# Grouped attention: row sums from a column of ones, and the scaling of the product on ScalarE

## What was changed

The values of the two heads get two more columns each (`HDS = 66`): ones in the high half, zeros in the low half, written once per layer by GpSimd. The product takes 65 columns, the last of which is the row sum. The grouped exponential no longer accumulates; VectorE takes the reciprocal of the sums from PSUM after the product; ScalarE scales each head into `mix` in an instruction of its own. The scale of the values, which was part of VectorE's scaling, is applied where `mix` has been transposed (`mixT_high`, `mixT_low`).

```diff
+HDS = HD + 2
-            kv_hi = sb("kv_hi", [P, T, P], F16, attn)
-            kv_lo = sb("kv_lo", [P, T, P], F16, attn)
+            kv_hi = sb("kv_hi", [P, T, 2 * HDS], F16, attn)
+            kv_lo = sb("kv_lo", [P, T, 2 * HDS], F16, attn)
...
+                pool.memset(kv_hi_heads[:, :, :, HD:HDS], 1.0).then_inc(ones_ready.sem, 1)
+                pool.memset(kv_lo_heads[:, :, :, HD:HDS], 0.0).then_inc(ones_ready.sem, 1)
...
+                if e < GROUPED:
+                    act.activation(prob[:, b, h, 0:S], bank[:, 2 * b + h, 0:S], ACT.Exp,
+                                   bias=neg_max[:, b, h:h + 1]).then_inc(exp_done.sem, 1)
+                    return
                 act.activation(prob[:, b, h, 0:S], bank[:, 2 * b + h, 0:S], ACT.Exp, bias=neg_max[:, b, h:h + 1],
                                accum_out=row_sum[:, t, h:h + 1]).then_inc(exp_done.sem, 1)
...
-                               ACT.Copy, scale=1.0 if gqa else sub_gain[:, :]).then_inc(mixT_hi_done.sem, 1)
+                               ACT.Copy, scale=kv_unit[:, :] if gqa else sub_gain[:, :]).then_inc(mixT_hi_done.sem, 1)
...
                 for h in range(2):
                     exp(l, e + 1, (t + 1) % T, h)
                 probT_high(l, e, t, 1)
+                if e:
+                    take_product(l, e - 1, (t - 1) % T)
...
+            def take_product(l, e, t):
+
+                act.wait_ge(inv_done.sem, inv_done.at(l, e))
+                act.activation(mix[:, t, 0:HD], bank[:, BANK_O + t % 2, 0:HD], ACT.Copy,
+                               scale=inv_sum[:, t, 0:1]).then_inc(mix_gqa.sem, 1)
+                act.activation(mix[:, t, HD:P], bank[:, BANK_O + t % 2, HDS:HDS + HD], ACT.Copy,
+                               scale=inv_sum[:, t, 1:2]).then_inc(mix_second.sem, 1)
...
-            def take_product(l, e, t):
-
-                dve.wait_ge(inv_done.sem, inv_done.at(l, e))
+            def grouped_sums(l, e, t):
+
+                o = BANK_O + t % 2
                 dve.wait_ge(o_done.sem, o_done.at(l, e))
-                dve.scalar_tensor_tensor(mix[:, t, :].rearrange("p (h d) -> p h d", d=HD),
-                                         bank[:, BANK_O + t % 2, 0:P].rearrange("p (h d) -> p h d", d=HD),
-                                         kv_out[:, :], spread(inv_sum[:, t, :], 2, HD), ALU.mult,
-                                         ALU.mult).then_inc(mix_gqa.sem, 1)
+                dve.reciprocal(inv_sum[:, t, :], bank[:, o, 0:2 * HDS].rearrange(
+                    "p (h d) -> p h d", d=HDS)[:, :, HD]).then_inc(inv_done.sem, 1)
...
                 row_max(l, e + 2, (t + 2) % T)
-                inverse_sums(l, e, t)
                 if e:
-                    take_product(l, e - 1, (t - 1) % T)
+                    grouped_sums(l, e - 1, (t - 1) % T)
...
-                last = product(t, bank[:, BANK_O + t % 2, h * HD:(h + 1) * HD], h, p // 2 * HD, HD, True)
+                last = product(t, bank[:, BANK_O + t % 2, h * HDS:h * HDS + HD + 1], h, p // 2 * HDS, HD + 1, True)
```

More of the change, by code:

```diff
@@ L334, in build @@
             kv_scale = sb("kv_scale", [P, 1], F32, attn)
-            kv_out = sb("kv_out", [P, 1], F32, attn)
             with ExitStack() as probing:
@@ L342, in build @@
             mix = sb("mix", [P, T, P], F32, attn)
+        kv_hi_heads = kv_hi[:, :, :].rearrange("p t (h d) -> p t h d", d=HDS)
+        kv_lo_heads = kv_lo[:, :, :].rearrange("p t (h d) -> p t h d", d=HDS)
         lam_in = qkT[:, 0, 0:4 * L * HD].rearrange("p (i l d) -> p i l d", i=4, l=L)
@@ L485, in build @@
         kv_back = Signal("kv_back", 0)
-        kv_step = Signal("kv_step", 4)
+        kv_step = Signal("kv_step", 3)
         kv_scaled = Signal("kv_scaled", 1)
@@ L506, in build @@
         mix_gqa = Signal("mix_gqa", 4 * T, credit=2)
+        mix_second = Signal("mix_second", 4 * T, credit=2)
+        ones_ready = Signal("ones_ready", 2)
         o_taken = Signal("o_taken", 4 * T, credit=1)
@@ L1140, in mixT_high @@
                 act.activation(one(hT_hi[:, at(p), t0 * P:(t0 + n) * P]), bank[:, mix_bank(e), 0:n * P],
-                               ACT.Copy, scale=1.0 if gqa else sub_gain[:, :]).then_inc(mixT_hi_done.sem, 1)
+                               ACT.Copy, scale=kv_unit[:, :] if gqa else sub_gain[:, :]).then_inc(mixT_hi_done.sem, 1)
             def values_high(l):
                 act.wait_ge(kv_scaled.sem, kv_scaled.at(l, 0))
-                act.activation(kv_hi[:, :, :], v[:, :, 0:P], ACT.Copy,
+                act.activation(kv_hi_heads[:, :, :, 0:HD], v[:, :, 0:P].rearrange("p t (h d) -> p t h d", d=HD), ACT.Copy,
                                scale=kv_scale[:, :]).then_inc(kv_hi_done.sem, 1)
@@ L1237, in _ @@
                     exp(l, GROUPED + 1, 1, h)
+                take_product(l, GROUPED - 1, T - 1)
                 for e in range(GROUPED, STEPS):
@@ L1624, in values_scale @@
                 dve.wait_ge(kv_step.sem, kv_step.at(l, 2))
-                dve.tensor_scalar(kv_out[:, :], kv_unit[:, :], 1 / P_SCALE, None, ALU.mult).then_inc(kv_step.sem, 1)
                 dve.reciprocal(kv_scale[:, :], kv_unit[:, :]).then_inc(kv_scaled.sem, 1)
-                dve.wait_ge(kv_step.sem, kv_step.at(l, 3))
             def values_low(l):
                 dve.wait_ge(kv_hi_done.sem, kv_hi_done.at(l, 0))
-                dve.scalar_tensor_tensor(kv_lo[:, :, :], v[:, :, 0:P], kv_scale[:, :], kv_hi[:, :, :], ALU.mult,
+                dve.scalar_tensor_tensor(kv_lo_heads[:, :, :, 0:HD], v[:, :, 0:P].rearrange("p t (h d) -> p t h d", d=HD),
+                                         kv_scale[:, :], kv_hi_heads[:, :, :, 0:HD], ALU.mult,
                                          ALU.subtract).then_inc(kv_lo_done.sem, 1)
@@ L1648, in mixT_low @@
                 dst, hi = one(hT_lo[:, at(p), cols]), one(hT_hi[:, at(p), cols]).bitcast(F32)
[L1649 to L1654, removed]
-            def take_product(l, e, t):
-                dve.wait_ge(inv_done.sem, inv_done.at(l, e))
+                dve.scalar_tensor_tensor(dst, bank[:, mix_bank(e), 0:n * P], kv_unit[:, :] if gqa else sub_gain[:, :],
+                                         hi, ALU.mult, ALU.subtract).then_inc(mixT_lo_done.sem, 1)
+            def grouped_sums(l, e, t):
+                o = BANK_O + t % 2
                 dve.wait_ge(o_done.sem, o_done.at(l, e))
-                dve.scalar_tensor_tensor(mix[:, t, :].rearrange("p (h d) -> p h d", d=HD),
-                                         bank[:, BANK_O + t % 2, 0:P].rearrange("p (h d) -> p h d", d=HD),
-                                         kv_out[:, :], spread(inv_sum[:, t, :], 2, HD), ALU.mult,
-                                         ALU.mult).then_inc(mix_gqa.sem, 1)
+                dve.reciprocal(inv_sum[:, t, :], bank[:, o, 0:2 * HDS].rearrange(
+                    "p (h d) -> p h d", d=HDS)[:, :, HD]).then_inc(inv_done.sem, 1)
             def grouped_step(l, e):
@@ L1755, in _ @@
             dve.sem_inc(mix_gqa.sem, 2)
+            dve.sem_inc(mix_second.sem, 2)
             dve.sem_inc(o_taken.sem, 1)
@@ L1806, in _ @@
                 probT_low(l, GROUPED - 1, T - 1, 1)
-                take_product(l, GROUPED - 1, T - 1)
+                grouped_sums(l, GROUPED - 1, T - 1)
                 second_map_in(l, 4, 0)
@@ L2022, in transpose_mix @@
                     pe.wait_ge(mix_gqa.sem, mix_gqa.at(l, p * T + (t0 + n - 1)))
+                    pe.wait_ge(mix_second.sem, mix_second.at(l, p * T + (t0 + n - 1)))
                     if e:
@@ L2060, in grouped_product @@
                     pe.wait_ge(mix_gqa.sem, mix_gqa.at(l, e - 2))
+                    pe.wait_ge(mix_second.sem, mix_second.at(l, e - 2))
                     if mixed_at(e):
@@ L2089, in diff_product @@
                     pe.wait_ge(mix_gqa.sem, mix_gqa.at(l, 4 * T - 1))
+                    pe.wait_ge(mix_second.sem, mix_second.at(l, 4 * T - 1))
                 pe.wait_ge(o_taken.sem, o_taken.at(l, e - GROUPED - 1))
@@ L2205, in _ @@
                 pe.wait_ge(kv_lo_done.sem, kv_lo_done.at(l, 0))
+                pe.wait_ge(ones_ready.sem, ones_ready.at(l, 1))
                 for e in range(GROUPED):
```

## The computation

```python
s = jnp.einsum('bqkgd,bskd->bkgqs', qb, k).astype(jnp.float32) * scale
p = jax.nn.softmax(s, axis=-1).astype(v.dtype)
return jnp.einsum('bkgqs,bskd->bqkgd', p, v)
```

## Baseline

| what | before |
|---|---|
| median time | 1761.21 us |
| the profiled execution: own time / span | 1761.92 / 1759.9 us |
| TensorE (PE) busy | 1690.6 us, 96% of the span |
| VectorE (DVE) busy | 1299.0 us, 74% |
| ScalarE (ACT) busy | 797.4 us, 45% |
| GpSimd (POOL) busy | 361.4 us, 21% |
| mean granted TensorE clock | 0.997 |

### One profiled run, no edit

How to read it: one execution, slowest core, us unless ns; L and a number is a source line. 1 busy time by engine, 2 the same in 40 slices (tenths; PEclk the granted TensorE clock), 3 DMA queues, 4 the chain that set the end, 5 groups by cost and what they waited for, 6 DMA issues and landing times. The chain is left out here.

```text
span 1759.9 us, 26876 instructions
## 1 busy us (share of the span) xinstructions
PE 1690.6 (96%) x10160; PEld 1235.3 (70%) x10160; DVE 1299.0 (74%) x2098; ACT 797.4 (45%) x1702; POOL 361.4 (21%) x526
## 2 busy tenths in 40 slices
PE   7999999999999999999999999999899999999998
PEld 6787667776676757676787876777666757575756
DVE  5688798777777767766557769986877777777564
ACT  4223776545434343334332338764545252525252
POOL 4412436440010101000024114463400101010001
PEclk9999999999999999999999999999999999999999
DMA  6373000202242424222134620002022424242222
GB/s 196 109 174 125 14 14 25 73 0 85 72 168 74 167 74 168 70 76 61 60 102 125 184 63 26 2 25 72 13 81 82 151 82 159 78 163 74 72 85 84
DMA packets 135424, 155.17 MB, mean 88 GB/s; under 512 B 5568, under 2 KB 97856, under 8 KB 135296
## 3 DMA queue, kind: packets, MB, share of 16 engines
q1 hardware_dynamic: 120240, 101.79, 20.0%
q0 software_dynamic: 14624, 50.09, 8.3%
q10 hardware_dynamic: 432, 1.57, 0.2%
HBM read 150.28 MB, written 3.15 MB: 87 GB/s over the span
## 5 line engine op out<-in xcount | busy, mean ns | idle before, releaser
L1949 PE MATMUL bank<-w_hi,hT_hi 128*128 128x512 f32 (+1 forms) x624 | 246.2, 395 | 12.2 <-DVE x L1724 7.0
L1951 PE MATMUL bank<-w_hi,hT_lo 128*128 128x512 f32 (+1 forms) x624 | 234.6, 376 | 0.0
L1950 PE MATMUL bank<-w_lo,hT_hi 128*128 128x512 f32 (+1 forms) x624 | 234.2, 375 | 0.0
L1949 PEld LDWEIGHTS bank<-w_hi,hT_hi 128*128 128x128 f32 x624 | 118.0, 189 | 48.3 <-DVE x L1724 10.5
L1128 ACT ACTIVATE stage<-bank,neg_max 128x512 f32<-128x512 f32 (+1 forms) x192 | 116.4, 614 | 47.2 <-PE bank L2034 40.2
L722 POOL DMA_DIRECT2D probe_f<-in_w_gate_up_dram x48 | 34.3, 715 | 503.5 <-DVE w_lo L1415 293.5
L1951 PEld LDWEIGHTS bank<-w_hi,hT_lo 128*128 128x128 f32 x624 | 118.1, 189 | 21.9
L1950 PEld LDWEIGHTS bank<-w_lo,hT_hi 128*128 128x128 f32 x624 | 118.4, 190 | 16.8
L2276 PE MATMUL bank<-half_hi,w_hi 128*128 128x384 f16 x368 | 120.0, 326 | 2.6 <-ACT stage L1053 2.6
L1575 DVE TENSOR_REDUCE neg_max<-bank 128x2 f32<-128x1024 f32 (+1 forms) x96 | 99.8, 1040 | 29.0 <-PE bank L1951 28.9
L2280 PE MATMUL bank<-half_hi,w_lo 128*128 128x384 f16 x368 | 120.0, 326 | 0.0
(11 more groups left out here) (251 smaller groups left out, 4587.1 us busy)
## 6 DMA issues: line engine op xcount, KB each, us to landing
probe_f<-in_w_gate_up_dram POOLq DMA_DIRECT2D x48, 512.0 KB, 6.1
x_raw<-in_w_gate_up_dram SPq DMA_DIRECT2D x44, 512.0 KB, 4.6
w_raw<-in_w_gate_up_dram SPq DMA_DIRECT2D x44, 512.0 KB, 4.9
w_raw<-in_w_in_dram SPq DMA_DIRECT2D x36, 512.0 KB, 3.7
w_raw<-in_w_down_dram SPq DMA_DIRECT2D x36, 512.0 KB, 3.8
probe_a<-in_w_gate_up_dram POOLq DMA_DIRECT2D x32, 512.0 KB, 5.6
w_raw<-in_w_out_dram SPq DMA_DIRECT2D x16, 512.0 KB, 3.7
probe_a<-in_w_gate_up_dram POOLq DMA_DIRECT2D x16, 256.0 KB, 4.5
```

Of the source, the lines that this page charges most:

```text
L1949: pe.matmul(out, a_hi, b_hi, start=first, stop=False)
L1950: pe.matmul(out, a_hi, b_lo, start=False, stop=False)
L1951: return pe.matmul(out, a_lo, b_hi, start=False, stop=last)
```

## Timing with the edit

Run time went up by 0.63%.

The changed kernel takes 1772.35 us (median of 4 runs, 1771.03 to 1775.11) against 1761.48 us before: a ratio of 1.0063, 95% interval 1.0045 to 1.0080, or 10.9 us slower.

The account below looks back on a forecast made before the run. It took ScalarE's floor, about 2.6 us a step, as the highest in the nearly full grouped stage. A gain of 0.08 us a step, 4 us in 48 steps, from 1761.48 us gave 1757.2 us, range 1750.5 to 1763.5.

Parts of the forecast that it names:

- The step that failed: Grouped stage: from the engines' floors it concluded a gain of 0.08 us a step, 4 us in 48 steps.
- a floor of work for each engine: Grouped stage, per step: VectorE falls to about 2.3 us, ScalarE rises to about 2.6, TensorE stands near 2.55.
- VectorE's relief: Grouped stage: VectorE loses the 332 ns scaling, some 70 ns already overlapped; about 0.26 us a step, 12.5 us in all.
- The way to the other side that was named: ScalarE waits for the reciprocal: scalings at 0.28 us plus 0.05 waiting, step 2.83 us, kernel 1766 us; slower overall 0.24.
- two times 0.2 us was estimated: ScalarE, grouped step: two added scalings of 64 columns at 0.2 us each, estimated from a 283 ns copy of 128 columns.
- the forecast 0.2 us freed: ScalarE, grouped step: two accumulator reads of 203 ns go, about half of each hidden, freeing some 0.2 us.
- the 65th column costs next to nothing: TensorE, grouped product: the added column, like GpSimd's two memsets, is worth next to nothing.

## Review

### Why the prediction was wrong

**The main cause.** The change put the reciprocal of the sums behind the row maximum on VectorE, and the scaling that needs it onto ScalarE. The mixed rows, and ScalarE's next high half, therefore came later, in a loop across three engines: reciprocal, scalings, transposes of the mixed rows, their high and low half, row maximum, next reciprocal, with a shorter way from the scalings over the next high and low half of the probabilities. That the order is the cause is shown; the links of the loop are read from the waits in the timeline. With the reciprocal alone moved ahead of the row maximum the kernel took 1760.53 us, 1.0001 times the kernel before, where the change as made took 1772.35 us, 1.0063 times. The 10.9 us are that one place in the order.

**What the loss looks like.** The gaps are the times from the scores of one step to those of the next. In every six steps, 1.37 of the 1.38 us between those two kernels lie in the two steps in which TensorE transposes mixed rows ahead of the scores. In the shorter of these two gaps TensorE idled 0.93 us for the mixed rows where it idles 0.54 with the reciprocal moved: all of the 0.39 us. In the longer one it idled 0.77 us for the mixed rows where it idles 0.35 with the reciprocal moved, and 0.40 us for a late low half where it idles not at all: 0.82 of the 0.98 us. So 0.81 us are spent waiting for mixed rows and 0.40 for a low half; what either way would cost without the other was not separated. Moving the scalings behind ScalarE's next high half frees the one and lengthens the other; the kernel then took 1774.24 us, so freeing the high halves alone is not enough.

**The step that failed.** The prediction worked out a floor of work for each engine (VectorE about 2.3 us a step, ScalarE 2.6, TensorE 2.55), took it that the step would fall towards the highest, and put the gain at 0.08 us a step, 4 us. The floors were not far off: busy time per step, from 190 to 220 us, went from 2.58 to 2.39 us on VectorE and from 2.44 to 2.56 on ScalarE (28.31 and 26.77 of 30 us at 2.74 us a step, against 25.95 and 27.75 at 2.77 with the reciprocal moved). What failed is the conclusion from them: a step is not set by one engine's average work, but, in two steps of six, by when the scaled rows arrive, and there the change cost 1.17 us in six steps where 0.08 a step was to be gained. VectorE's relief was also taken for worth something everywhere. It was not: three gaps of six are the same to within 0.07 us before and after (2.64, 2.49, 2.35 us against 2.67, 2.56, 2.33), and in the one whose weight loads were looked at, from the scores in the step of row tile 3 to those in the step of tile 4, TensorE waited for no other engine that the profile shows.

**The way to the other side that was named.** The prediction did name this very mechanism, ScalarE waiting for the reciprocal behind the row maximum before its next high half, but priced it at 0.05 us of waiting a step and, with each scaling at its full 0.28 us, 1766 us in all. The wait itself is larger, 9.0 us over 48 steps, 0.19 us a step; and what it delays on other engines (in 60 us, VectorE's waiting for high halves went from 0.9 to 10.0 us and TensorE's for mixed rows from 3.2 to 5.9) was not priced at all. The range ended at 1763.5 us, below the time of the case that it named.

**Terms that were right.** ScalarE's scalings start 0.21 us apart and occupy it 0.41 us a step, where two times 0.2 us was estimated. Two exponentials without accumulation take 1.14 us (228.09 to 229.23 us in the timeline), 0.57 each, against 0.66 from one exponential to the next before (224.93 to 225.59): the forecast 0.2 us freed. That the 65th column costs next to nothing held too: a product of 65 columns takes 193 ns where one of 64 took 194, and with the ones alone the kernel took 1763.1 us, 1.0008 times the kernel before (0.9998 to 1.0018).

**Why the repaired order gains nothing either.** With the reciprocal moved, VectorE has 0.19 us a step less and the kernel is still level with the one before. Against the kernel before, its two mixed gaps are shorter by 0.03 and 0.17 us, but the gap after the first of them, from the step of row tile 1 to that of tile 2, is longer by 0.31. Two parts of the change that the prediction left out lie there. One is the scale of the values, which moved to the transposed rows: for 512 columns ScalarE's instruction went from 0.60 to 0.69 us and VectorE's from 0.69 to 0.75, one behind the other, and with VectorE scaling the product as before the gap is longer by just this 0.15 us (2.42 against 2.27). The other 0.16 us come with TensorE's wait for the second head's signal. Of the seven kernels measured, four have this wait, and the product there starts 0.25 to 0.26 us behind the low half of the transposed rows; in the three without it 0.10 to 0.11.

ScalarE's added work sits in the mixed steps. With one of the two scalings and TensorE's wait for it left out, the kernel took 0.9979 times the kernel before, and those two gaps shortened by 0.27 and 0.26 us. Some 0.2 us of each is the second scaling, which starts 0.20 us behind the first; the rest fits the wait, since the transposes in the longer gap start 0.05 us behind the last scaling instead of 0.14. With the sums accumulated in the exponential as before and the scaling still on ScalarE, which gives it the most work of all, the kernel took 1.0028 times. So the work left VectorE where its relief shortened few steps, and came to ScalarE where it is waited for.

The Trainium skill, "Perfetto Trace Analysis", section "Optimizing Scalar/DVE Operations", says that where VectorE is saturated, moving some work to ScalarE may make sense. The runs here show the condition under which it does not: the move brought a loss of 0.63% as ordered and nothing when reordered, since VectorE at 28.31 of 30 us was the fullest by its busy time, but three steps of six did not get shorter when it had less to do.

### What to carry to other kernels

When work moves from one in-order engine to another, write down for each operand where its producer stands in the producer's order and where its consumer stands in the consumer's, and go round once: a long instruction ahead of a short one that another engine needs can close a loop that no engine's busy time shows. Write down the signals too: one instruction made into two gave TensorE one more signal to wait for, and 0.16 us went with it in one step of six. Cut the cycle into its steps (here the gaps between score products) before averaging it; steps with different limits do not share a gain. When all engines get less busy and the time grows, look for order, not for work, and try first to move the one short instruction.

### What the runs showed of the hardware

A scale that is read from a tile costs ScalarE some 0.1 us more than a constant one: 0.38 to 0.48 us for 256 columns, 0.60 to 0.69 us for 512. The Trainium skill, "ScalarE: Activation LUTs", section "What ACT_TABLE_LOAD costs", gives about 93 ns for each such operand; the trace agrees.

The accumulator read of 203 ns costs only about 0.09 us in a chain of exponentials (0.66 us from one to the next with it, 0.57 without). Its record overlaps both neighbours: one lies at 225.50 to 225.70 us, where the exponential ahead of it ends at 225.61 and the next begins at 225.59. Of a 64-column scaling's 320 ns only 0.20 to 0.21 us keep the next instruction from starting.

One more signal for TensorE to wait for went with 0.15 us ahead of a product, though the signal had been given long before: in the kernel with the reciprocal moved, the scaling that gives it ended at 220.88 us and the product started at 223.42, 0.26 us behind the low half that it waited for last. That the wait itself takes the time is the likely reading; no run changed it alone.
